# One Fourier group in each of four recurrence steps, VectorE's evictions in thirds between scans, x through GpSimd's queue, outer projection units in any weight slot

### Which function is being tuned?

```python
h = rmsnorm(x, p["norm1_g"]) * (1 + sc1) + sh1          # sh1, sc1, ... from silu(cond) @ w_mod
z = h @ p["w_in"]
zx, zg, zf, zc, zs, zgate = jnp.split(z, SPLIT_POINTS, axis=-1)
xc = dwconv1d(zx, lru_conv_w, lru_conv_b, (2, 1))       # then rglru_direction, forward and backward:
#   r, i = sigmoid(block_diag(xc, wa, ba)), sigmoid(block_diag(xc, wx, bx))
#   a = exp(-8 * r * softplus(-lam));  u = sqrt(1 - a*a) * (i * xc);  h_t = a_t * h_(t-1) + u_t
y_a = (gelu(zg) * (h_f + h_b)) @ lru_out
yf = fft2(zf4, axes=(1, 3), norm="ortho").real;          y_b = yf @ fourier_out
uc = dwconv1d(za * sigmoid(zb), conf_dw_w, ...);         y_c = silu(layernorm(uc)) @ conf_out
y_d = (bs * dwconv1d(cs * xs, sc_conv_w, ...)) @ sc_out
x = x + g1 * (sum(sigmoid(zgate + b_gate) * branches) @ w_o)
uf = dwconv((rmsnorm(x, norm2_g) * (1 + sc2) + sh2) @ ffn_up)   # 3x3 over the grid, 1-row form for context
x = x + g2 * ((gelu(ff_a) * ff_v) @ ffn_down)
```

### What was edited?

FILL puts one Fourier group (`f1`, `f2`) into each of steps 2 to 5 instead of two into each of steps 2 and 3, and the first `xs`/`cs` pair of GSEQ into step 7. VectorE's evictions in a step are cut in thirds, which stand after the product, before the long scan and after it. VectorE instead of ScalarE evicts the last Fourier product. ScalarE evicts `f1` ahead of the square roots. The loads of x go from SyncE's queue to GpSimd's, between weight units. The units of `wo` may lie in any of the eight slots. The stage after the recurrence starts at bank 3, the stage `zg` of layer 1 goes round seven banks, and its last normalisation is spread between evictions. The first six `up` projections are in another order.

```diff
@@
-                (l, "zf", 1), (l, "DC"), (l, "DP"), (l, "DS"), (l, "zx", 2), (l, "zg", 3), (l, "zb", 0), ...
+                (l, "zf", 1), (l, "zg", 3), (l, "DC"), (l, "DP"), (l, "DS"), (l, "zx", 2), (l, "zb", 0), ...
@@
-GSEQ = ([("xs", i) for i in range(4)]
+GSEQ = ([("xs", i) for i in range(1, 4)]
@@ place_units
-        slots = range(8)
-        if kind == "wo" and key[2] < 2:
-            slots = (6, 7)
-        if kind == "up" or (kind == "wo" and key[2] >= 2):
-            slots = range(6)
+        slots = range(6) if kind == "up" else range(8)
@@ FILL: before the conv, before recur 0, before recur 1, after it
     ([("zg", 4), ("zf", 0)], [("zf", 1)], [], []),
     ([("zg", 5)], [("zf", 2)], [("zf", 3)], []),
-    ([], [("f1", 0), ("f1", 1)], [("f2", 0)], [("f2", 1)]),
-    ([("zg", 6)], [("f1", 2), ("f1", 3)], [("f2", 2)], [("f2", 3)]),
-    ([("zg", 7)], [("zb", 0)], [("zb", 1)], []),
-    ([("za", 0)], [("za", 1)], [], []),
-    ([("zb", 2)], [("zb", 3)], [], []),
+    ([("zg", 6)], [("f1", 0), ("zg", 7)], [("f2", 0)], []),
+    ([("zb", 0)], [("f1", 1), ("zb", 1)], [("f2", 1)], []),
+    ([("za", 0)], [("f1", 2), ("za", 1)], [("f2", 2)], []),
+    ([("zb", 2)], [("f1", 3), ("zb", 3)], [("f2", 3)], []),
     ([("za", 2)], [("za", 3)], [], []),
+    ([("xs", 0)], [("cs", 0)], [], []),
 ]
-UPZ = [(0, 0), (0, 1), (1, 0), (1, 1), (0, 2), (1, 2)]
+UPZ = [(0, 0), (0, 1), (1, 0), (0, 2), (1, 1), (1, 2)]
@@ pe_program
-                banks(0, 5)
+                banks(0, 7 if l else 5)
                 step("zg", l)
@@
                 banks(0, 8)
+                st["i"] = 3
@@ act_program
-                        evac(("yfp", l, i), ("fp", l, i), act2[:, i, 0:512], same, AF.Copy)
@@
-                            for m in range(8):
-                                affine("n1", 1, 2, m)
+                        if l and (b, i) in ((0, 2), (0, 3), (1, 0), (1, 1)):
+                            k = 4 * b + i - 2
+                            affine("n1", 1, 2, 2 * k)
+                            affine("n1", 1, 2, 2 * k + 1)
@@
+                    fill(l, [it for it in FILL[c][1] if it[0] == "f1"])
                     if c:
                         roots(l, c - 1)
-                    fill(l, FILL[c][1])
+                    fill(l, [it for it in FILL[c][1] if it[0] != "f1"])
                     recur(l, c, 0)
@@ dve_program
+            def unfolded(l, i, part):
+                if part == 0:
+                    ...
+                    copy(None, act2[:, i, 1024:1025], psr.of(("fx", l, i))[:, 0:1], [psr.k(("fx", l, i))])
+                    tt(None, act2[:, i, 512:1024], fold[:, 0:512], psr.of(("fb", l, i))[:, :], ALU.add)
+                elif part == 1:
+                    tt(None, act2[:, i, 1025:1536][:, ::-1], fold[:, 1:512], psr.of(("fb", l, i))[:, 1:512], ALU.subtract,
+                       [psr.k(("fb", l, i))])
+                else:
+                    w.wait_ge(pe_done, at(("fp", l, i)))
+                    copy(("yfb", l, i), act2[:, i, 0:512], psr.of(("fp", l, i))[:, :], [psr.k(("fp", l, i))])
+            def fill(l, items, third=None):
+                for kind, i in items:
+                    if kind == "zf" and third in (None, 2):
+                        folded(l, i)
+                    elif kind == "f1" and third in (None, 0):
+                        spectra(l, i)
+                    for b in range(3) if third is None else (third,):
+                        if kind == "za":
+                            glu(l, i, b)
+                        elif kind == "f2":
+                            unfolded(l, i, b)
+                        elif kind == "cs":
+                            gate_in(l, i, b)
-            def scan(l, c, d):
+            def scan(l, c, d, beside=()):
                 ...
                 tt(("u", l, c, d), i_, i_, sdir[d], ALU.mult)
-                own()
+                fill(l, beside, 0)
+                own(("u", l, c, d))
                 for lo, hi, init in ((0, 256, 0.0), (256, 512, 0.0), (512, 1536, ...)):
+                    if lo == 512:
+                        fill(l, beside, 1)
                     ...
+                fill(l, beside, 2)
@@
-                    if c:
-                        scan(l, c - 1, 0)
-                    fill(l, FILL[c][1])
-                    if c:
-                        scan(l, c - 1, 1)
-                    fill(l, FILL[c][2])
-                    if c:
+                    fill(l, [it for it in FILL[c][1] if it[0] == "f1"])
+                    rest = [it for it in FILL[c][1] if it[0] != "f1"]
+                    if c:
+                        scan(l, c - 1, 0, rest)
+                        scan(l, c - 1, 1, FILL[c][2])
                         total(l, c - 1)
+                    else:
+                        fill(l, rest + FILL[c][2])
@@ pool_program
+            def x_load(b):
+                h.dma_start(out=XS[:, :, BLK[b]], in_=xin[:, :, BLK[b]]).then_inc(x_blk[b], 16)
+            section("start", upto=(0, "mod", 3))
+            x_load(0)
             section("start", upto=(0, "mod", 7))
             w.wait_ge(dve_done, at(("ident",)))
-            for u in range(8):
-                section("mod", u, upto=(0, "zg", 1))
+            section("mod", 1, upto=(0, "zg", 0))
+            x_load(1)
+            section("mod", 2, upto=(0, "zg", 1))
+            x_load(2)
@@ sp_program
-            h.dma_start(out=XS[:, :, BLK[0]], in_=xin[:, :, BLK[0]]).then_inc(x_blk[0], 16)
             h.dma_start(out=PT[:, :], in_=pt_d[0]).then_inc(pt_in, 16)
-            for b in (1, 2):
-                w.wait_ge(pe_done, at(("mod", 0, 2 * b + 2)))
-                h.dma_start(out=XS[:, :, BLK[b]], in_=xin[:, :, BLK[b]]).then_inc(x_blk[b], 16)
```

More of the change, by code:

```diff
@@ L40, in _units @@
         seq += [(l, "zg", 0), (l, "zg", 1), (l, "zx", 0), (l, "zg", 2), (l, "zf", 0), (l, "bdx"), (l, "bda"), (l, "zx", 1),
-                (l, "zf", 1), (l, "DC"), (l, "DP"), (l, "DS"), (l, "zx", 2), (l, "zg", 3), (l, "zb", 0), (l, "za", 0), (l, "zx", 3),
+                (l, "zf", 1), (l, "zg", 3), (l, "DC"), (l, "DP"), (l, "DS"), (l, "zx", 2), (l, "zb", 0), (l, "za", 0), (l, "zx", 3),
                 (l, "zb", 1), (l, "za", 1)]
@@ L70, in g_units @@
     for step in GSEQ:
-        if step[0] == "xs" and step[1] % 2 == 0:
-            out += [(l, "xs", step[1] // 2), (l, "cs", step[1] // 2)]
+        if step == ("xs", 1):
+            out = [(l, "xs", 0), (l, "cs", 0)]
+        if step == ("xs", 2):
+            out += [(l, "xs", 1), (l, "cs", 1)]
         if step[0] == "sv" and step[1] % 2 == 0:
@@ L585, in gate_step @@
                     elif br == 1:
-                        w.wait_ge(act_done, at(("yfp", l, 3)))
                         w.wait_ge(dve_done, at(("yfb", l, 3)))
@@ L820, in fill @@
                         evac(("fat", l, i), ("fa", l, i), fold[:, 0:512], same, AF.Copy)
-                        evac(("yfp", l, i), ("fp", l, i), act2[:, i, 0:512], same, AF.Copy)
+                    elif kind == "xs":
+                        w.wait_ge(pool_done, at(("scz", l, i)))
+                        for b in range(3):
+                            evac(("scx", l, i, b), ("xs", l, i, b), line(PD[:, i, :], 258, b, 1), lambda a: lview(a, b), AF.Copy)
             def roots(l, c):
@@ L875, in act_program @@
             w.wait_ge(par_in, 48)
+            for ci in range(2):
+                act(("scond",), scond[:, :, ci], pg[:, 8 + 8 * ci:16 + 8 * ci], AF.Silu)
             w.wait_ge(dve_done, at(("lamabs",)))
             act(("lamexp",), small[:, 3, :], small[:, 1, :], AF.Exp)
-            for ci in range(2):
-                act(("scond",), scond[:, :, ci], pg[:, 8 + 8 * ci:16 + 8 * ci], AF.Silu)
             for m in range(8):
@@ L918, in act_program @@
                     if s[0] == "xs":
[L919 to L922, removed]
+                        fill(l, [s])
                     elif s[0] == "cc":
@@ L1030, in zx_evac @@
                     copy(("zxp", l, c, b), line(PD[:, c % 2, :], 259, b, 2), lview(psr.of(("zx", l, c, b))[:, :], b), [psr.k(("zx", l, c, b))])
-            def fill(l, items):
-                for kind, i in items:
[L1034 to L1061, removed]
@@ L1063, in scan, with folded @@
-            def scan(l, c, d):
+            def folded(l, i):
+                w.wait_ge(act_done, at(("zft", l, i)))
+                w.wait_ge(pe_done, at(("zf", l, i, 1)))
+                z1 = psr.of(("zf", l, i, 1))[:, :]
+                copy(None, zn[:, i:i + 1], fold[:, 0:1])
+                tt(None, act2[:, i, 512:1024], z1, fold[:, 1:513][:, ::-1], ALU.add)
+                tt(("zfold", l, i), act2[:, i, 1024:1536], z1, fold[:, 1:513][:, ::-1], ALU.subtract, [psr.k(("zf", l, i, 1))])
@@ new lines, in glu, with spectra @@
+            def glu(l, i, b):
+                w.wait_ge(act_done, at(("confb", l, i, b)))
+                w.wait_ge(pe_done, at(("za", l, i, b)))
+                pv = line(cpad[i], 286, b, 15)
```

(29 more changed lines are left out.)

### Where does the old version spend its time?

The page is one execution under the profiler, slowest core; times in us unless marked ns, Lnnn a source line. Parts: engine busy times, 40 slices in busy tenths (PEclk is TensorE's granted clock), DMA queues, the critical chain, the costliest instruction groups (busy, mean ns, idle before and its releaser), DMA issues.

```text
span 2472.0 us, 36091 instructions; the slowest of 8 cores (2456.0 to 2472.0 us)
## 1 busy us (share of the span) xinstructions
PE 2186.3 (88%) x12944; PEld 963.2 (39%) x12944; DVE 971.3 (39%) x1341; ACT 950.3 (38%) x1360; POOL 419.5 (17%) x421
## 2 busy tenths in 40 slices
PE   2487978999998989997998788799999999999797
PEld 1133323444443434443443333244444444444343
DVE  1136574135445422322122656722644442322213
ACT  2556773254222522222145666523622252222211
POOL 1123334111112011110002323500000201111000
PEclk9698978999999999998998899799999999999898
DMA  9253444765876599999443434344352459999922
GB/s 189 65 108 78 75 97 71 157 114 117 193 133 123 146 231 236 228 221 256 127 109 84 86 82 89 74 95 90 76 153 35 120 136 232 228 228 225 259 46 103
DMA packets 117253, 340.61 MB, mean 138 GB/s; under 512 B 21076, under 2 KB 21332, under 8 KB 117080
## 3 DMA queue, kind: packets, MB, share of 16 engines
q1 hardware_dynamic: 84392, 220.78, 34.7%
q0 software_dynamic: 32688, 117.52, 27.7%
HBM read 267.47 MB, written 25.20 MB: 118 GB/s over the span
## 4 chain that ended last, share of the span: by engine, by line
PE 72%; SPq 7%; DMA 6%; ACT 6%; issue 4%; DVE 4%; POOL 0%; DVEq 0%; ACTq 0%; POOLq 0%
PE ps L457 53%; PE ps L739 9%; SPq L1455 6%; PE ps L722 5%; PE ps L506 2%; DMA XS<-PD 2%; DMA XS<-xin 2%; ACT XS L757 1%; DMA WS<-wpack 1%; DVE R L1074 1%; DVE R L981 1%; ACT R L757 1%; PE ps L489 1%; SPq L1416 1%; ACT L757 1%
## 5 line engine op out<-in xcount | busy, mean ns | idle before, releaser
L457 PE MATMUL ps<-hT,WS 128*128 128x512 bf16 x5568 | 1282.6, 386 | 56.8 <-ACT hT L757 30.6
L457 PEld LDWEIGHTS ps<-hT,WS 128*128 128x128 bf16 x5568 | 547.0, 99 | 751.2 <-issue 134.9
L1297 POOL DMA_DIRECT2D WS<-wpack x226 | 124.6, 559 | 1454.3 <-PE ps L457 412.0
L755 ACT ACTIVATE PD<-ps 128x512 bf16<-128x512 f32 x204 | 113.9, 599 | 479.1 <-DMA XS<-PD 194.5
L457 PE MATMUL ps<-R,WS 128*128 128x512 bf16 x1152 | 284.2, 384 | 12.5 <-DMA WS<-wpack 10.8
L995 DVE CAST PD<-ps 128x512 bf16<-128x512 f32 x180 | 117.9, 689 | 429.1 <-DMA XS<-PD 166.9
L757 ACT ACTIVATE TG<-ps,dpl 128x512 f32<-128x512 f32 x192 | 132.0, 687 | 375.9 <-PE ps L457 375.8
L739 PE MATMUL ps<-R,WS 128*128 128x512 bf16 x1056 | 237.5, 381 | 0.0
L722 PE MATMUL ps<-XS,DG 96*32 96x512 bf16 x2156 | 156.6, 408 | 44.3 <-DMA XS<-PD 31.0
L991 DVE SCALAR_TENSOR_TENSOR TG<-TG,ps 128x512 f32<-128x512 f32 x144 | 99.0, 687 | 236.9 <-ACT TG L757 207.5
L457 PEld LDWEIGHTS ps<-R,WS 128*128 128x128 bf16 x1152 | 111.7, 99 | 148.9 <-issue 22.3
(11 more groups left out here) (114 smaller groups left out, 1696.6 us busy)
## 6 DMA issues: line engine op xcount, KB each, us to landing
WS<-wpack POOLq DMA_DIRECT2D x218, 512.0 KB, 9.6
XS<-PD SPq DMA_DIRECT2D x462, 212.8 KB, 8.1
XS<-PD SPq DMA_DIRECT2D x256, 96.4 KB, 2.2
XS<-xD SPq DMA_DIRECT2D x24, 768.0 KB, 9.8
WS<-PD SPq DMA_DIRECT2D x66, 212.8 KB, 8.7
xD<-XS SPq DMA_DIRECT2D x6, 2048.0 KB, 8.8
XS<-XS SPq DMA_DIRECT2D x96, 101.5 KB, 2.2
XS<-PD SPq DMA_DIRECT2D x96, 96.2 KB, 5.9
```

The source lines that it names most:

```text
L457: ins = h.matmul(out, lhsT=a, rhs=b, start=(i == 0), stop=(i == n - 1))
L755: ins = h.activation(out=out, in_=in_, func=func, scale=scale)
L1297: h.dma_start(out=WS[:, slot, 0:n], in_=wpack[state["next"]][:, 0:n]).then_inc(ws_full[slot], 16)
```

### How fast was the old version?

| | |
|---|---|
| median of 3 runs | 2496.92 us (2473.5 to 2628.03) |
| profiled execution, its own time | 2473.54 us |
| its span, slowest core (all cores) | 2472.0 us (2456.0 to 2472.0) |
| TensorE busy | 2186.3 us (88%) |
| VectorE, ScalarE, GpSimd busy | 971.3, 950.3, 419.5 us |
| granted TensorE clock, mean of the eight cores | 0.938 to 0.944 |

### Faster or slower?

Change in run time: +1.2%.

| | before | changed |
|---|---|---|
| median of all runs | 2485.21 us | 2527.76 us |
| lowest run | 2472.22 us | 2504.15 us |
| profiled execution, its own time | 2473.54 us | 2505.16 us |
| its span, slowest core | 2472.0 us | 2503.6 us |
| ratio, 95% interval | | 1.0124 [1.0104, 1.0144] |

Each median takes in runs in which one die was held at a lower clock (up to 2628 and 2762 us); the ratio leaves such runs out. The forecast was 2416 us.

A forecast was written before the change was run, and what follows sets the result against it. TensorE is busy for 88% of the span, so only its waits can be won: 15 + 34 + 8 + 5 = 62 us off 2473.5 us, 2412 us. Likeliest 2416 us, as the median before stood higher; range 2385 to 2455.

The forecast's parts named there:

- The start: Second part of x lands by about 55 us, the second block starts near 75, the third near 95: 15 us off.
- The waits between two Fourier groups: Recurrence: the second group's waits of 4.55 and 3.12 us for evictions, twice a layer, 15.3 us, go with one group a step.
- The spread groups can make small new ones: I take 17 us a layer: Recurrence: gross 23.6 us a layer, lowered for remaining chain waits and small new ones to 17, 34 in all.
- The wait of 8.25 us after the last step: After the recurrence's last step TensorE waits 8.25 us for VectorE to free three banks; starting at bank 3, this goes.
- The outer projection: Layer 0 only: first group's 10.8 us wait for a weight load; eight slots instead of two send it earlier, 8 us off.
- The reordered up projections and the wider bank ring: Reordered first up projections, and the wider bank ring in layer 1: perhaps 5 us off together.
- The cross-engine chain paces each step, so that the waits only move: Recurrence: the chain, not Fourier groups, sets the pace; only start and projection pay, about 2450 us; within 2% had chance 0.30.

### Why was the prediction wrong?

It forecast 62 us off and the kernel became 1.24% slower, about 31 us. The main cause is one placement: the evictions of the second Fourier half were cut in thirds and put inside VectorE's backward scan, in four steps of each layer. Put back in one piece behind the scans, with everything else of the change kept, they bring the ratio to the kernel before from 1.0124 to 0.9973: 1.5%, or 37 us. A second cost, nearly as large, is late weight loads: with one matrix less held and loaded, on top of that, another 1.1%, 28 us, went.

**The start, forecast 15 us off: right, and a little small.** ScalarE could start on the second part of x at 50.6 us, where 55 was expected and 72.8 it was before. The copies of x in GpSimd's queue, ahead of the weights, let the third block's projection begin at 89.3 us instead of 110.1. That is 20.8 us, and it is the one large gain that the change has.

**The waits between two Fourier groups, 15.3 us a layer, forecast to go: they went.** No wait of that kind is left in the trace. The count of what left was right; the count of what comes in was not. And one group in each step was not needed for it: with the table of before put back, two groups in a row, and all else of the change kept, these waits are 0.4 us a layer. What is left of the change there is that ScalarE evicts the first Fourier half ahead of its square roots and VectorE ahead of its scans, which is the likely cause, not run alone. TensorE's waits for ScalarE's recurrence activations were some 9 us a layer longer in that kernel, so more than half of the gain went again.

**"The spread groups can make small new ones: I take 17 us a layer", the step that failed.** The recurrences became 30.0 and 22.9 us longer (24.7 for the same matmuls). I took an eviction that is cut and moved forward for one that frees its bank earlier at no price. But VectorE takes its instructions in order. A third in front of the scan must wait for TensorE's matmul and ScalarE's copy of this step, and the scan, which needed neither, waits with it: 26.1 us over eight steps, up to 4.3 us at once. TensorE meanwhile stands for banks that VectorE frees behind that scan. So each of the two waits for the other, step after step. TensorE's waits for VectorE in the two recurrences were 29.9 and 30.8 us before, 45.9 and 46.6 in the changed kernel, and 30.2 and 31.9 with the evictions of the second half whole. The Trainium skill, "Perfetto Trace Analysis", section "Optimizing Scalar/DVE Operations", says that where ScalarE or VectorE is not saturated but makes bubbles on other engines, breaking up instructions may let work finish sooner. Here VectorE was 39% busy and did make the bubbles, and cutting the Fourier evictions made the kernel slower, since the first piece of each brought a wait for another engine into the chain; the measurement decides.

Two single changes each hid this. With the table of before put back and the thirds kept the kernel took 2461.72 us, and with all evictions whole and the spread table kept it took 2465.83 us. Each would have been called the culprit alone. The table sets how many steps hold a Fourier eviction inside a scan, the thirds set whether it stands there at all; undoing either takes most of it away. Both owe their place below the kernel before to the start, some 20 us: their recurrences take 322.0 and 319.0 us with the old table, 328.0 and 321.7 with whole evictions, and took 315.9 and 317.7 before. With the old table kept in thirds VectorE's waits for ScalarE's Fourier copy are 11.0 us over four steps, against 26.1 over eight, and no load is late.

**What the prediction did not see: the weight slots.** The three Fourier matrices stay in the ring of eight slots until the last group is done, now in step 5 and not in step 3, beside two recurrence matrices that stay to the end. Three slots are left for all other units, and GpSimd, which sends the loads, does so between its own recurrence work. The changed kernel's GpSimd in layer 1, ahead of step 5's second projection:

```profile
1518.27 3.12 POOL L1356 TENSOR_TENSOR R<-R 128x1536 bf16<-128x1536 bf16 x1 [2.08 <-DVE R L982]
1521.36 2.74 POOL L1343 TENSOR_TENSOR TG<-R 128x1536 f32<-128x1536 f32 x1
1524.05 1.12 POOL L1324 DMA_DIRECT2D WS<-wpack  x2
```

The load stands behind these two in GpSimd's order and goes out at 1524.05, 6.4 us after TensorE was done with the recurrence groups, and TensorE waits for it until 1529.4. Such waits are 14.8 and 9.5 us in the two recurrences; the kernel before and the old table with all else changed have none. In the kernel with the Fourier evictions whole they are 29.7 us, and with one matrix less held and loaded they go and the ratio falls from 0.9973 to 0.9861, 28 us. (That run computes another transform; its matmuls are the same. It does not part the slot from the load, but leaving out two other loads a layer changed nothing: 1.0113 against 1.0124.) With both costs away the recurrences take 304.0 and 304.8 us against 315.9 and 319.5 before (317.7 without eight matmuls that only that stretch of before holds): 12 to 13 us a layer, in reach of the 17 that the prediction took. The Trainium skill, "Perfetto Trace Analysis", section "Optimization Strategy", reads consistent bubbles on an engine that should be saturated as a sign that there may not be enough SBUF or PSUM for the next tile. The trace agrees, for weight slots: twice a layer a wait in the same place, 6.5 and 8.2 us in layer 0, 4.1 and 5.4 us in layer 1.

**The wait of 8.25 us after the last step, forecast to go: it moved.** In layer 1 the last step's recurrence groups wait 4.46, 1.18 and 2.25 us and the projections behind them 3.64 us, all for VectorE's evictions of the `cs` projection that was moved into this step: 11.5 us, where 8.25 and a wait of 3.15 for the eviction of `za` stood. Nothing was won, and with all evictions whole it is 12.7 us.

**The outer projection, forecast 8 us off: nothing.** The wait of 10.8 us for its weights is gone. Behind it stood another that it had covered: TensorE waits 5.07 us for ScalarE's squares of the updated x, which stand behind VectorE's first update (the last section shows what held that up), and the first feed-forward conv waits 12.6 us for its shifted copies instead of 6.3. From the first gated-conv matmul to that conv, layer 0 takes 454.0 us, before 451.2. What makes the copies late was not tested.

**The reordered up projections and the wider bank ring, taken at 5 us**, were not run alone. What they bring in layer 1 lies in the 3.2 us that the changed kernel is shorter behind that layer's recurrence and the 2.0 us that it is shorter just ahead of it. In layer 0, where the stage with the first up projections became 2.8 us longer, their part cannot be told.

**"The cross-engine chain paces each step, so that the waits only move"** was named as the strongest way to the other side, and put at 2450 us. It is what happened, but I let it return the gain to zero and not below: I had no term for waits that the new order itself makes.

TensorE's busy time grew as well, a term that the prediction did not have: layer 0's same matmuls took 271.0 us in the changed recurrence at a granted clock of 0.86, 261.7 before at 0.87, and 260.1 at 0.90 with both costs away. A part of it is seen in the second halves of the Fourier groups. Before, TensorE's last eight matmuls of such a group, in layer 1:

```profile
1453.68 1.04 PE L561 MATMUL ps<-WS,XS 128*128 128x256 bf16 x8
```

and in the changed kernel, with the busy times of the stretch from 1505.8 to 1511.8 us, in which 0.54 is the granted clock:

```profile
1509.83 1.91 PE L559 MATMUL ps<-WS,XS 128*128 128x256 bf16 x8
1505.80:1511.80 6.00, 6.00 (x25) 2.65 (x23) 3.00 (x4) 3.42 (x4) 2.63 (x1) 0.54 0.00 0
```

The grant was 1.00 before (1452 to 1456) and is 0.54 here, close to the lower of the clock's two levels, 1.2 GHz; TensorE had just waited 1.39 and 2.47 us for VectorE. Three of the eight Fourier groups ran so in the changed kernel, none before. In every other variant of the changed kernel some ran so too: two with all evictions whole, seven with the table of before put back. So neither the thirds nor the spread alone brings it, and what does was not tested.

Not settled: what VectorE's copy of the last Fourier product costs by itself (with ScalarE doing it again the ratio was 1.0121 [1.0026, 1.0215]; at equal granted clock its slowest cores took about 0.5% less than the changed kernel's), what is left of the loss if only the late loads are taken away and the thirds stay, and whether the thirds of the gate evictions are worth anything; with all evictions whole (0.9971) and with only the Fourier ones whole (0.9973) they cannot be told apart.

### What carries over to other kernels?

An eviction moved forward into an in-order engine's chain brings its producer with it: before moving it, ask not only who waits for its result but what it waits for itself, and whether the instruction behind it could have run without that. When work is spread over more steps, count what is held for as long as it lasts (slots, banks), not only what each step does. And where two parts of a change are suspected, undoing each alone can clear both: the test that decides keeps both parts and undoes only the place where they meet.

### What did the runs show of the hardware?

Ten small VectorE instructions, 8 elements on each partition, stand ahead of the first update of x. One that takes 0.16 us elsewhere took 7.54 us in the changed kernel, and one took 9.86 us before. The changed kernel, VectorE's timeline:

```profile
787.71 7.54 DVE L986 TENSOR_SCALAR der<-modT 128x8 f32<-128x8 f32 x1
...
795.83 0.16 DVE L986 TENSOR_SCALAR der<-modT 128x8 f32<-128x8 f32 x1
```

and GpSimd's:

```profile
786.43 5.93 POOL L1337 MEMSET PD<- 128x1706 bf16 x4
792.30 2.92 POOL L1331 TENSOR_TENSOR DG<-ident4t,PT 96x768 bf16<-96x768 bf16 x2
```

It ends at 795.25, as GpSimd's run of six instructions does (795.22). In the kernel before the two ends agree as well, 788.30 and 788.26:

```profile
778.44 9.86 DVE L985 TENSOR_SCALAR der<-modT 128x8 f32<-128x8 f32 x1
```

```profile
785.27 2.99 POOL L1304 TENSOR_TENSOR DG<-ident4t,PT 96x768 bf16<-96x768 bf16 x2
```

The Trainium skill, "SBUF — State Buffer", section "Terms", says that VectorE and GpSimd share a port pair which one of them holds exclusively for a full instruction while the other is blocked. The trace agrees in kind, and shows the block lasting over six GpSimd instructions in a row. In the kernel before, though, the long instruction starts at 778.44, 1.0 us ahead of GpSimd's first memset and while GpSimd is still sending weight loads. No run here moved GpSimd's work, so that it is the port is the reading that fits, not a thing shown. Before the change it cost nothing: TensorE was waiting for weights until 785.9, and VectorE's first update of x then still had to wait for its matmuls.
